# A recurrent pair over three slots, DMA transposes, and the gate product on VectorE, in a two-layer decoder step

### What does this kernel compute?

```python
def rmsnorm(x, g):
    xf = x.astype(jnp.float32)
    y = xf * lax.rsqrt(jnp.mean(xf * xf, axis=-1, keepdims=True) + EPS)
    return (y * g.astype(jnp.float32)).astype(x.dtype)
...
def recurrent_layer(x, conv_buf, h0, pos, g, w_in, conv_w, conv_b, w_r, b_r, w_i, b_i, lam, w_out):
    u = rmsnorm(x, g)
    xb, gate = jnp.split(u @ w_in, 2, axis=-1)
    xc, new_buf = causal_conv(xb, conv_buf, conv_w, conv_b)
    hs, hT = rg_lru(xc, h0, pos, w_r, b_r, w_i, b_i, lam)
    y = (hs.astype(x.dtype) * jax.nn.silu(gate)) @ w_out
    return x + y, new_buf, hT.astype(x.dtype)
...
    r = jax.nn.sigmoid((jnp.einsum('btni,nij->btnj', xh, w_r).reshape(B, T, D_RNN) + b_r).astype(jnp.float32))
    ig = jax.nn.sigmoid((jnp.einsum('btni,nij->btnj', xh, w_i).reshape(B, T, D_RNN) + b_i).astype(jnp.float32))
    log_a = -LRU_C * r * jax.nn.softplus(-lam.astype(jnp.float32))
    a = jnp.exp(log_a)
    mult = jnp.sqrt(-jnp.expm1(2.0 * log_a))
    mult = jnp.where(pos[None, :, None] == 0, 1.0, mult)
    bterm = mult * ig * xb.astype(jnp.float32)
...
        h = a_t * h + b_t
```

### Which lines change?

A pair of the recurrent layer is spread over three slots: in slot t its convolution, in t+1 its gates, gate path and decays, in t+2 multiplier, scan and gate product. XC gets a third buffer, laid over EXT. The gate product moves from GpSimd to VectorE, and the copy of the last state (keep_h) from VectorE to ScalarE. Blocks from the fifth on are transposed by DMA from XS, or from a second buffer that alternates with it, into UT, one block a slot, four slots ahead; the TensorE transposes and their eviction by VectorE go for these. The norm's gain is multiplied into the rows of W_in instead, by VectorE after each part has landed (the first 256 columns of each half by ScalarE and GpSimd). Weight loads are put in another order, and those for later are issued in later slots. The history taps run once for two pairs. ScalarE's square writes its unused output to other places.

```diff
-        XC, A2M, TR, SG, TI = [pair(0), pair(1)], pair(3), [pair(4), pair(2)], [pair(5), pair(6)], pair(7)
+        XC, A2M, TR, SG, TI = [pair(0), pair(1), EXTP[:, :, 31:]], pair(3), [pair(4), pair(2)], [pair(5), pair(6)], pair(7)
...
+        def scaled(b):
+
+            return FN[:, 512:1024].bitcast(BF16) if b % 2 and b < 22 else XS[:, :]
...
         def blocks(t):
 
-            return (4, 5) if t == 0 else (t + 5,) if t + 5 < NB else ()
+            return (t + 4,) if t + 4 < NB else ()
...
                 if t == 0 and ci == 0:
                     e.wait_ge(act_w, half + 1)
                     e.wait_ge(pool_w, half + 1)
-                elif t == 1 and ci == 0:
-                    e.wait_ge(ld_win[0][half], 16)
-                elif t in (2, NP, NP + 2) and ci == 0:
-                    e.wait_ge(ld_win[l][t % NP + half], 16)
+                elif (t, half) in GAIN_OF and ci == 0:
+                    e.wait_ge(dve_w, GAIN_OF[t, half])
                 if t % 4 == 0 and ci == 0 and half == 0:
-                    e.wait_ge(dve_ut, t + 4)
+                    if t:
+                        e.wait_ge(ld_ut[0], 8 * t)
+                        e.wait_ge(ld_ut[1], 8 * t)
+                    else:
+                        e.wait_ge(dve_ut, 4)
...
                 if o % 4 == 0:
-                    e.wait_ge(dve_hg if l else pool_hg, o % NP + 4)
+                    e.wait_ge(dve_hg if l else dve_hg0, o % NP + 4)
...
             for t in range(2 * NP):
                 inproj(t, 0, 0)
                 inproj(t, 1, 0)
-                if t == 0:
-                    transposes(4)
+                if 0 < t <= NP:
+                    lru_gates(t - 1, 0)
+                    inproj(t - 1, 0, 1)
+                    inproj(t - 1, 1, 1)
+                    lru_gates(t - 1, 1)
                 sample(t)
                 if t >= LAG:
                     out(t - LAG)
-                inproj(t, 0, 1)
-                if t < NP:
-                    lru_gates(t, 0)
-                    inproj(t, 1, 1)
-                    lru_gates(t, 1)
-                else:
+                if t >= NP:
+                    inproj(t, 0, 1)
                     inproj(t, 1, 1)
                     grouped(t)
-                for b in blocks(t)[-1:]:
-                    transposes(b)
...
-                if t >= 2 and ci == 0:
-                    e.wait_ge(pool_hg, t - 1)
-                    e.wait_ge(dve_hst, t - 1)
-                e.activation(out=XC[t % 2][:, ci, :], in_=PA[:, ci, :], func=AF.Identity, scale=vcol(c, V_CW0 + 3),
+                if t >= 3 and ci == 0:
+                    e.wait_ge(dve_hg0, t - 2)
+                    e.wait_ge(act_hst, t - 2)
+                e.activation(out=XC[t % 3][:, ci, :], in_=PA[:, ci, :], func=AF.Identity, scale=vcol(c, V_CW0 + 3),
                              bias=vcol(c, V_CB)).then_inc(act_xc, 1)
 
...
+            def keep_h(t):
+                j = t % 4
+                e.wait_ge(dve_scan, 2 * t + 2)
+                e.activation(out=HSTp[:, 2 * j:2 * j + 2, :], in_=XC[t % 3][:, :, T - 1:T], func=AF.Copy).then_inc(act_hst, 1)
...
             def first_weights(half):
                 e.wait_ge(ld_w0[half], 16)
-                e.activation(out=W_in[0][:, 0:4, half * D:half * D + 256], in_=W0F[half][:, 0:4, :], func=AF.Copy).then_inc(act_w, 1)
+                for k in range(4):
+                    last = e.activation(out=W_in[0][:, k, half * D:half * D + 256], in_=W0F[half][:, k, :], func=AF.Identity,
+                                        scale=vcol(k, V_ANORM))
+                last.then_inc(act_w, 1)
...
             for t in range(2 * NP):
                 if t < NP:
+                    if t > 2:
+                        keep_h(t - 3)
                     if t:
+                        for b in blocks(t):
+                            square(b)
+                            if b < NP:
+                                rstd(b)
+                    conv_tap(t, 0)
+                    if t == 0:
+                        e.wait_ge(ld_wi, 16)
+                        e.activation(out=W_i[:].rearrange("p n j -> p (n j)"), in_=XR[3][:, :], func=AF.Copy).then_inc(act_w, 1)
+                    elif t > 1:
+                        multiplier(t - 2)
+                    conv_tap(t, 1)
+                    if t == 0:
+                        square(4)
+                        rstd(4)
+                        e.wait_ge(dve_der, 6)
+                    else:
+                        tanhs(t - 1, 0)
+                        silu(t - 1)
+                        tanhs(t - 1, 1)
                         decay(t - 1)
-                    conv_tap(t, 0)
-                    for b in blocks(t)[:1]:
-                        square(b)
-                        if b < NP:
-                            rstd(b)
-                    conv_tap(t, 1)
-                    if t:
-                        multiplier(t - 1)
-                    else:
-                        e.wait_ge(dve_der, 6)
-                        square(5)
-                        rstd(5)
-                    tanhs(t, 0)
-                    silu(t)
-                    tanhs(t, 1)
                 else:
                     if t == NP:
+                        keep_h(t - 3)
+                    if t < NP + 2:
+                        multiplier(t - 2)
+                    if t == NP:
+                        keep_h(t - 2)
+                        tanhs(t - 1, 0)
+                        silu(t - 1)
+                        tanhs(t - 1, 1)
                         decay(t - 1)
                     else:
                         zscale(t - 1)
                     ext_in(t, 0)
                     ext_in(t, 1)
-                    if t == NP:
...
             def ut(b):
-                src = PT0[b] if b < 4 else POB
-                s = b % 4
                 e.wait_ge(pe_tr, b + 1)
-                if b >= 8:
-                    e.wait_ge(pe_g, 8 * (b // 4) - 8)
-                row = V_BNORM if b >= NP else V_ANORM
-                e.tensor_tensor(out=UT[(b // 4) % 2][:, :, s * 128:(s + 1) * 128], in0=src.rearrange("p (k t) -> p k t", t=128),
-                                in1=VT[:, :, row:row + 1].to_broadcast([128, NCH, 128]), op=ALU.mult).then_inc(dve_ut, 1)
+                e.tensor_copy(out=UT[0][:, :, b * 128:(b + 1) * 128], in_=PT0[b].rearrange("p (k t) -> p k t", t=128)).then_inc(dve_ut, 1)
+
+            def gain(l, j, half):
+
+                c0, c1 = half * D + j * 512, half * D + j * 512 + 512
+                if l == 0 and j == 0:
+                    c0 += 256
+                e.wait_ge(ld_win[l][2 * j + half], 16)
+                for k in range(NCH):
+                    w = W_in[l][:, k, c0:c1]
+                    last = e.tensor_scalar(out=w, in0=w, scalar1=vcol(k, V_BNORM if l else V_ANORM), scalar2=0.0,
+                                           op0=ALU.mult, op1=ALU.add)
+                last.then_inc(dve_w, 1)
 
             def vmul(t):
...
                     e.tensor_tensor_scan(out=h, data0=TR[t % 2][:, ci, :], data1=h, initial=HSTp[:, c, 0:1],
                                          op0=ALU.mult, op1=ALU.add).then_inc(dve_scan, 1)
 
-            def keep_h(t):
+            def gate_h(t):
                 j = t % 4
                 e.wait_ge(dve_scan, 2 * t + 2)
-                h = XC[t % 2][:, :, T - 1:T]
-                e.tensor_tensor(out=HSTp[:, 2 * j:2 * j + 2, :], in0=h, in1=h, op=ALU.max).then_inc(dve_hst, 1)
+                e.wait_ge(act_sil, t + 1)
+                if t >= 8:
+                    e.wait_ge(pe_out, 4 * (t // 4) - 4)
+                e.tensor_tensor(out=HG[(t // 4) % 2][:, 2 * j:2 * j + 2, :], in0=XC[t % 3], in1=SG[t % 2],
+                                op=ALU.mult).then_inc(dve_hg0, 1)
...
             for t in range(2 * NP):
+                if 2 <= t < NP + 2:
+                    bterm(t - 2)
+                    scan(t - 2)
+                    gate_h(t - 2)
+                if t < NP:
+                    conv(t, 0)
+                    conv(t, 1)
+                    if t == 0:
+                        gain(0, 0, 0)
+                    elif t == 1:
+                        gain(0, 1, 0)
+                        gain(0, 0, 1)
+                    elif t == 2:
+                        gain(0, 1, 1)
                 if 0 < t <= NP:
                     vmul(t - 1)
-                if t < NP:
-                    conv(t, 0)
-                    if t == 0:
-                        ut(4)
-                    conv(t, 1)
-                else:
+                if t >= NP:
                     pooled(t, 0)
                     pooled(t, 1)
                     sample(t)
@@ -1000,13 +1058,10 @@
                     residual(t - LAG)
                 if t > NP:
                     gate_z(t - 1)
-                if 0 < t <= NP:
-                    bterm(t - 1)
-                    scan(t - 1)
-                for b in blocks(t)[-1:]:
-                    ut(b)
```

(156 more changed lines are left out.)

61 lines of the change are left out of this document (31 added, 30 removed).

### Where does the old version spend its time?

One profiled execution on the slowest core, in us unless ns is written; L12 is line 12 of the kernel. 1 busy time (PEld: TensorE's weight loads), 2 busy tenths in 40 slices (PEclk: granted clock), 3 DMA queues, 4 the chain that ended last, 5 costly groups with the idle time before them and its releaser, 6 DMA issues.

```text
span 511.9 us, 8332 instructions; the slowest of 8 cores (506.5 to 511.9 us)
## 1 busy us (share of the span) xinstructions
PE 424.9 (83%) x2312; PEld 198.8 (39%) x2312; DVE 395.1 (77%) x501; ACT 306.0 (60%) x442; POOL 257.0 (50%) x315
## 2 busy tenths in 40 slices
PE   2667477898887896878888999979979999999991
PEld 1233133343333343333444455434435455444440
DVE  2737959999999999999979756876875775787565
ACT  5369689989988987886865332324644542443322
POOL 0456758867677758666667502333430641232131
PEclk9978788899999998989989989999989999999996
DMA  7999999978952233321325432722213322322185
GB/s 237 247 180 218 187 208 169 176 153 124 223 185 97 88 126 124 124 92 73 120 87 146 143 124 78 230 100 83 83 43 123 105 83 83 104 83 83 42 277 202
DMA packets 30868, 69.77 MB, mean 136 GB/s; under 512 B 2435, under 2 KB 15747, under 8 KB 30806
## 3 DMA queue, kind: packets, MB, share of 16 engines
q1 hardware_dynamic: 19350, 57.17, 33.6%
q0 software_dynamic: 11472, 12.06, 17.1%
HBM read 63.64 MB, written 18.36 MB: 160 GB/s over the span
## 4 chain that ended last, share of the span: by engine, by line
PE 42%; DVE 21%; issue 13%; DMA 11%; POOL 7%; ACT 5%; DVEq 1%; SPq 1%; POOLq 0%; ACTq 0%
PE PG L303 13%; PE PO L470 10%; PE PA L303 8%; DMA W_in<-a_w_in 7%; DVE WK L733 6%; DMA HG<-a_w_in 3%; PE PR L328 3%; DVE WK L759 3%; DVE ST L766 2%; PE PO L276 2%; DVE WK L797 2%; POOL HG L1083 2%; PE PG L380 2%; DVE WK L723 2%; ACT L552 2%
## 5 line engine op out<-in xcount | busy, mean ns | idle before, releaser
L303 PE MATMUL PG<-UT,W_in 128*128 128x512 bf16 x512 | 127.3, 400 | 13.4 <-DMA W_in<-a_w_in 7.0
L303 PE MATMUL PA<-UT,W_in 128*128 128x512 bf16 x512 | 121.7, 393 | 1.6 <-DVE UT L717 1.6
L470 PE MATMUL PO<-W_out,HG 128*128 128x512 bf16 x464 | 104.9, 379 | 4.3 <-POOL HG L1083 3.9
L543 ACT ACTIVATE WK<-PG 128x1024 f32<-128x1024 f32 x32 | 32.8, 1024 | 96.1 <-PE PG L303 90.6
L303 PEld LDWEIGHTS PG<-UT,W_in 128*128 128x128 bf16 x512 | 51.8, 102 | 82.4 <-issue 29.5
L733 DVE SCALAR_TENSOR_TENSOR WK<-PA,VT,WK 128x511 f32<-128x511 f32 (+2 forms) x96 | 71.7, 747 | 12.6 <-ACT WK L534 5.5
L303 PEld LDWEIGHTS PA<-UT,W_in 128*128 128x128 bf16 x512 | 50.5, 101 | 60.1 <-issue 9.5
L1115 POOL COPY ST<-EXT 128x15 f32<-128x15 f32 x32 | 11.4, 360 | 111.9 <-ACT EXT L574 111.9
L470 PEld LDWEIGHTS PO<-W_out,HG 128*128 128x128 bf16 x464 | 44.4, 98 | 58.4 <-issue 7.9
L717 DVE TENSOR_TENSOR UT<-PO,VT 128x1024 bf16<-128x1024 bf16 x30 | 36.5, 1216 | 37.1 <-PE PO L276 36.9
L759 DVE TENSOR_TENSOR_SCAN WK<-WK,ST 128x512 f32<-128x512 f32 x32 | 43.4, 1398 | 3.6 <-DVE WK L749 3.6
(11 more groups left out here) (174 smaller groups left out, 655.6 us busy)
## 6 DMA issues: line engine op xcount, KB each, us to landing
XR<-x_p SPq DMA_DIRECT2D x34, 512.0 KB, 4.8
XN<-x_p SPq DMA_DIRECT2D x30, 512.0 KB, 4.2
x_p<-XR SPq DMA_DIRECT2D x16, 512.0 KB, 3.0
y_p<-XR SPq DMA_DIRECT2D x16, 512.0 KB, 2.9
W_in<-b_w_in POOLq DMA_DIRECT2D x4, 1024.0 KB, 17.9
W_in<-a_w_in POOLq DMA_DIRECT2D x2, 1024.0 KB, 29.3
W_out<-a_w_out POOLq DMA_DIRECT2D x2, 1024.0 KB, 36.3
W_out<-b_w_out POOLq DMA_DIRECT2D x2, 1024.0 KB, 15.0
```

Of the source, the lines that this page charges most:

```text
L303: last = e.matmul((PG if half else PA)[:, ci, :], lhsT=W_in[l][:, k, m * 128:(m + 1) * 128], rhs=ut[:, k, :], start=(k == 0), stop=(k == N ...
L470: last = e.matmul(bank[:, half, :], lhsT=hg[:, k, s * 128:(s + 1) * 128], rhs=W_out[l][:, k, half * 512:(half + 1) * 512], start=(k == 0), ...
L543: e.activation(out=SG[t % 2], in_=PG[:, :, :], func=AF.Silu).then_inc(act_sil, 1)
```

### What were the times without the change?

| what | value |
|---|---|
| median of 3 runs (lowest, highest) | 516.12 us (515.29, 516.4) |
| profiled execution, its time | 513.47 us |
| its span, slowest core (all cores) | 511.9 us (506.5 to 511.9) |
| TensorE matmul busy | 424.9 us, 83% |
| VectorE busy | 395.1 us, 77% |
| ScalarE busy | 306.0 us, 60% |
| GpSimd busy | 257.0 us, 50% |
| chain that ended last, by engine | TensorE 42%, VectorE 21%, issue 13%, DMA 11%, GpSimd 7%, ScalarE 5% |
| mean granted TensorE clock, slowest core | 0.949 |

### What was expected?

No single engine bounds the first layer, where VectorE is busiest; TensorE bounds the second. About 10 us kept in the first layer, 4 at the start and 4 in the second give -18 us, 498 us; forecast 499 us, range 482 to 517.

### What happened to the run time?

The edit cost 3.9% of the run time.

The changed kernel takes 536.18 us (median of 4 runs, 534.88 to 536.46), the kernel before 515.7 us (515.24 to 516.4). The ratio is 1.0391, interval 1.0369 to 1.0413: slower by 20.5 us, where 499 us was forecast. The profiled execution has a span of 533.3 us on its slowest core, against 511.9 us.

What follows compares the result with a forecast made beforehand.

Steps and rivals of the forecast that it cites:

- the strongest rival: Group boundaries: DMA transposes are slow, TensorE idles some 4 us at each of seven, 28 us in all; 526 us; no chance given.
- 4 were forecast for that layer: Second layer: TensorE transposes worth 7.5 us go, half expected to be given back where a group of four blocks ends: -4 us.
- the sum: Whole kernel: about 10 us kept in the first layer, -4 us at the start, -4 us in the second layer; -18 us, 498 us.
- 10 us of shorter slots: First layer: VectorE's load falls by about 13 us net, three slots let it show, and about 10 us are kept.
- the next limit: First layer: ScalarE, little relieved and busy 15.62 of 20 us, becomes the limit after VectorE.
- 9.7 us at most: VectorE in the first layer: gain multiplications for the second layer's weights, 16 operations, at most 16 x 0.61 us.
- the wait at the start: Start: the second pair waits for its weights until 60.76 us; the first layer's gain multiplications lie mostly in this wait.
- the 4 us that the new order of loads was to save there: Start: loading the branch half first, with gates one slot later, lets convolution begin sooner: about -4 us.
- the 22.9 us that the forecast took off VectorE: First layer: VectorE loses keep_h, sixteen two-column copies of 1434 ns, 22.9 us.

### Why was the prediction wrong?

The forecast was 499 us, 17 us faster; the change made the kernel 20.5 us slower, 536.18 us. It named the side that came, slow DMA transposes, as the strongest rival with 526 us, and gave it too little weight and the wrong form. In the profiles of the slowest cores two places lose: slots 7 to 9 some 22 us, and the change from the first layer to the second 13.3 us; the rest of the kernel is some 15 us shorter.

- **Main cause.** The blocks' transposes went from TensorE to the 16 DMA engines, the last of each group of four with one slot of lead; block loads lost one of six slots of lead; and the second layer's weight loads were moved into slots 5 to 8, where they keep these engines full (DMA share 1.04 from 127 to 190 us). The four transposes issued from 117 to 177 us, while these weights load, land after 14.0 to 19.2 us; those issued at 90 and 100 us and after 190 us, while none load, after 3.0 to 8.2 us. So slots 7 and 9 take 26 us each in place of 14: in slot 7 TensorE waits 11.9 us for a transpose and its granted clock falls (0.67 from 140 to 160 us, the lower level, 1.2 GHz, for much of it), in slot 9 ScalarE waits 13.1 us for a block load of 16.48 us. Slots 7 to 9 are 22.4 us longer. With the weight loads left out 12.4 us came back (523.78 us), with the same loads spread over slots 2 to 14 it was 8.6 us (527.61 us). The same late loads in the kernel before, whose transposes are on TensorE, cost nothing (515.88 us) at the same DMA share of 1.05. The two kernels differ in more than the transposes; that these and the block loads are what the weight loads hurt is read from the waits, and no run changed the transposes cleanly alone.
- **The rival's form.** The rival had TensorE idle 4 us at each of seven boundaries between groups of four blocks, 28 us in all. TensorE waited for transposes 14.3 us in all, in two waits between 60 and 230 us. In the second layer nearly all transposes land in 3.0 to 4.1 us and no such wait is to be seen; from its first residual to the end the kernel took 6.0 us less, where 4 were forecast for that layer. The waits lie where the DMA engines are full. The step that failed: the wait was spread evenly over the boundaries, and no term of the sum had the weight loads, though the diff moves them to where a group of four blocks must be complete for slot 8.
- **The change of layers.** This step too had no term in the sum. ScalarE takes 28.8 us from its first tap of slot 15 to its first read of slot 16, against 15.5 us in the kernel before (28.4 to 28.8 us on all eight cores, against 13.8 to 15.6). In slot 16 it first makes the multiplier of pair 14, waits 4.2 us for that pair's scan to copy its last state, and only then makes the gates and decays of pair 15, all ahead of the second layer's first read; in the kernel before it made the gates of pair 15 in slot 15 and only that pair's decays ahead of this read. About 2.5 of the 13.3 us come back up to the second layer's first residual. With the weight loads, the gains and the old place of the multiplier all away it still takes 25.6 us. No run changed the order there, so what another order would give is open.
- **The first layer's slots.** From VectorE's lighter load (the copy of the last state and the transposes' evictions out, the gate product in) 10 us of shorter slots were kept, with ScalarE named as the next limit. That engine was right, and the size wasn't. VectorE's busy time fell from 13.3 to 12.2 us a slot in undisturbed slots, but slots stayed at 13.8 to 15.2 us in the changed kernel, against 13.6 to 14.1 before: ScalarE is busy 12.8 us of each (12.4 before), and the multiplier stood behind a later pair's tap. With the multiplier moved ahead, 7.4 us came back, most of it in two slots with waits; undisturbed ones became 13.6 to 14.0 us.
- **The gains and the start.** The gains were priced at 9.7 us at most in the first layer's run, and those of the first layer's weights were put into the wait at the start. All 64 take 21.4 us of VectorE, and with them left out 10.5 us came back. The size was about right for the slots, and the start absorbs most of its share: without the gains slot 2 began some 2 us sooner (2.4 and 2.1 us in two pairs of runs, medians of eight cores). Of the 4 us that the new order of loads was to save there, 2.3 came: ScalarE's first tap of slot 2 begins at 52.3 us in place of 54.6. The load that lands at 60.76 us, taken for the second pair's, is the gate half for the third and fourth; slot 2 waits for it.
- **The sum.** Without the weight loads, with the multiplier ahead and without the gains the kernel took 504.6 us, 2.1% less than before. So with these three costs away the change is about 11 us ahead, and they, 12.4, 7.4 and 10.5 us, take more than that. It isn't a saving that the change could show as it stands: two of the three leave out work that must be done, and no run left the weight loads out of the kernel before.

What isn't settled: how much of the 12.4 us is the transposes' lead and how much their own packets. With the transposes put back on TensorE, at the end of a slot, the kernel took 604.3 us, for a new wait on the output's eviction, which says nothing on it. Giving the block loads their old lead of six slots made it 539.57 us: they no longer held up ScalarE, slots 7 to 9 became 3.1 us shorter, the wait for transposes grew from 14.3 to 21.3 us, and more was lost elsewhere, most of it from slot 16 on, for a reason that stays open.

The Trainium skill ("Advanced Engine Details and Errata", section on X-Bar Transpose) says that transpose DMAs on this chip are as fast as regular ones. The trace of the changed kernel disagrees: the 28 transposes add 64.51 - 57.17 = 7.34 MB and 29,568 packets to the sync queue, none of these packets over 256 bytes. Summed packet by packet, those of at most 256 bytes take 52.6 us of all 16 engines, 7.2 us per MB; the 57.17 MB of plain transfers in the kernel before take 33.6% of 511.9 us, 172 us, or 3.0 us per MB. The Trainium skill ("DMA: Bandwidth & Descriptors", rules for kernel authors) also says that transfers issued from different engines run on the same 16 DMA engines. The trace is in line with it: while loads issued by GpSimd ran, a transpose issued by the sync engine took 16.27 us.

### What carries over to other kernels?

Moving work from an engine to the DMA engines must be priced in the stretch where these are fullest, not by a mean landing; before moving, look at what else was rescheduled into that stretch, and give the transfer as much lead as a load of that stretch takes (no run here tried more lead for the transposes). A relieved engine shortens a slot only down to the next engine's busy time in it, so compare both per slot before a saving is kept. A deeper pipeline also has to drain where the program changes over: price that place by itself, and measure stretches by an operation whose place in its slot the change leaves alone. Savings and costs of a many-part change are best told apart by taking suspected costs away one by one and then all together: here the ratios multiplied. What is left then still holds costs that nobody suspected.

### What was not expected of the hardware?

- A copy of 128x2 values took 1434 ns on VectorE on average and 191 ns on ScalarE. The time wasn't the copy's own: in the kernel before, 15 of the 16 copies overlap GpSimd's gate product (L1083) and end 20 to 30 ns after it, after 1025 to 1955 ns; the one beside no GpSimd instruction took 152 ns. So most of the 22.9 us that the forecast took off VectorE were a wait for the product that moved in the same change. No run left the copy on VectorE with the product gone from GpSimd.

```profile
70.61 0.15 DVE L766 TENSOR_TENSOR ST<-WK 128x2 f32<-128x2 f32 x1
...
111.76 2.36 POOL L1083 TENSOR_TENSOR HG<-WK 128x1024 bf16<-128x1024 f32 x1 [1.39 <-DVE WK L759]
112.59 1.55 DVE L766 TENSOR_TENSOR ST<-WK 128x2 f32<-128x2 f32 x1
```

- GpSimd's cast of 128x512 went from 610 to 948 ns a piece without a change of its own shape. In the changed kernel 13 of the 32 took 1.41 to 1.44 us, each begun while VectorE ran a product of 128x1024 in line 769; the other 19 took 0.60 to 0.61 us. GpSimd's square of 128x1024 went from 2579 to 1891 ns; that was not tried.
- 256 KB transposed by DMA landed in 3.0 us at the quietest and 19.2 us at the worst; the sync engine was held up to 9.6 us by issuing one.
